# Attention beside an MLP: the order of the value products and the MLP's matmuls

## The diff under test

In `attention` of the tensor engine the call `values(i, d)` stands ahead of the loop over the unit's MLP groups, where it stood behind the loop and the row sums. Nothing else differs.

```diff
@@ -569,6 +569,7 @@
                 p, m_, nm = unit(i, d)
                 if d + 1 < nunits(i):
                     scores(i, d + 1)
+                values(i, d)
                 for k in groups(i, d):
                     if i > 0:
                         cur = fbank(k)
@@ -578,7 +579,6 @@
                 if p > 0:
                     for h in heads_summed(m_, nm):
                         row_sum(i, p - 1, h, 13 - cur)
-                values(i, d)
 
         def fold_queries():
             pe.wait_ge("iA1", 16)
```

## What the kernel has to compute

```python
D_MODEL = 1024; BATCH = 16; SEQ = 4096; N_HEADS = 8; KV_LORA = 128; D_FF = 4096

h = rmsnorm(x, g_mix)
z = h @ w_in        # pool channels, query latent, key/value latent, rotary key, gates
a = pool_mixer(u_pool, ...)
bm = mla_mixer(c_q, c_kv, k_rope_in, ...)
#   sc = (qn . k_nope + qr . k_rope) * scale, causal
#   p  = softmax(sc);  o = p @ v;  o @ w_proj
x = x + (gate_a * a + gate_b * bm) @ w_out
hm = rmsnorm(x, g_mlp)
x = x + square(relu(hm @ w_mlp_in)) @ w_mlp_out
out = rmsnorm(x, g_final)
```

## Baseline

| | before |
|---|---|
| time, median of 3 runs | 5090.73 us |
| lowest, highest | 4667.21, 5101.84 us |
| profiled execution, own time | 4654.21 us |
| its span (slowest core; all cores 4634.3 to 4653.1) | 4653.1 us |
| TensorE matmul (PE) busy | 4451.2 us, 96% |
| VectorE (DVE) busy | 2861.6 us, 61% |
| ScalarE (ACT) busy | 2297.4 us, 49% |
| mean granted TensorE clock, share of full speed | 0.985 to 0.988 |

### Profiler output for the unedited kernel

How to read it: one execution, slowest core, us unless ns; L and a number is a source line. 1 busy time by engine, 2 the same in 40 slices (tenths; PEclk the granted TensorE clock), 3 DMA queues, 4 the chain that set the end, 5 groups by cost and what they waited for, 6 DMA issues and landing times.

```text
span 4653.1 us, 59611 instructions; the slowest of 8 cores (4634.3 to 4653.1 us)
## 1 busy us (share of the span) xinstructions
PE 4451.2 (96%) x21448; PEld 1888.4 (41%) x21448; DVE 2861.6 (61%) x3820; ACT 2297.4 (49%) x3054; POOL 83.2 (2%) x160
## 2 busy tenths in 40 slices
PE   5899999999999999999999999999999999999998
PEld 2334443444434444434444444444444443444333
DVE  5645556566666676676636465666666666776661
ACT  4352635446365374475434445363644645646532
POOL 1010100000000000000000000000000000000000
PEclk9999999999999999999999999999999999999999
DMA  8786665554443422422444343433334233232233
GB/s 155 176 153 171 143 167 139 129 161 124 140 121 112 161 67 93 156 82 68 162 146 159 132 161 118 165 109 133 114 101 155 96 116 114 90 118 86 82 109 131
DMA packets 143713, 594.84 MB, mean 128 GB/s; under 512 B 16320, under 2 KB 16320, under 8 KB 137280
## 3 DMA queue, kind: packets, MB, share of 16 engines
q1 hardware_dynamic: 120960, 511.01, 32.8%
q0 software_dynamic: 22464, 80.03, 10.6%
HBM read 609.13 MB, written 61.87 MB: 144 GB/s over the span
## 4 chain that ended last, share of the span: by engine, by line
PE 84%; DVE 9%; ACT 3%; issue 2%; DMA 1%; SPq 0%; DVEq 0%; ACTq 0%; POOLq 0%
PE ps L492 20%; PE ps L507 19%; PE ps L545 10%; PE ps L523 9%; PE ps L429 7%; PE ps L530 6%; PE ps L374 4%; PE ps L476 4%; PE ps L464 2%; DVE h L884 2%; DVE wsum L956 1%; PE ps L441 1%; DVE rt L915 1%; DVE pooled L960 1%; ACT PT L731 1%
## 5 line engine op out<-in xcount | busy, mean ns | idle before, releaser
L731 ACT ACTIVATE PT<-ps 128x1024 bf16<-128x1024 f32 (+3 forms) x1152 | 1034.1, 950 | 705.5 <-PE ps L530 699.7
L1045 DVE TENSOR_TENSOR es<-es,PT 128x1024 f32<-128x1024 f32 (+3 forms) x1032 | 1159.4, 1123 | 99.1 <-ACT PT L731 73.9
L492 PE MATMUL ps<-h,ring 128*128 128x512 bf16 x4096 | 956.3, 386 | 16.0 <-ACT nrstd L687 9.0
L507 PE MATMUL ps<-fT,ring 128*128 128x512 bf16 x4096 | 934.0, 380 | 5.2 <-ACT rs L716 3.3
L523 PE MATMUL ps<-qabs,ckvn 128*128 128x512 bf16 (+3 forms) x2304 | 560.9, 365 | 55.6 <-ACT PT L731 55.5
L492 PEld LDWEIGHTS ps<-h,ring 128*128 128x128 bf16 x4096 | 381.8, 99 | 565.9 <-issue 155.6
L507 PEld LDWEIGHTS ps<-fT,ring 128*128 128x128 bf16 x4096 | 378.6, 98 | 529.4 <-issue 111.6
L545 PE MATMUL ps<-PT,ckvtok 128*128 128x512 bf16 (+3 forms) x2304 | 554.0, 363 | 0.4 <-DVE PT L1020 0.4
L1076 DVE TENSOR_TENSOR fT<-rb 128x512 bf16<-128x512 f32 x256 | 177.2, 692 | 595.7 <-ACT rb L742 595.7
L680 ACT ACTIVATE sq<-xb 128x1024 bf16<-128x1024 f32 x192 | 201.8, 1053 | 601.4 <-DVE xb L1082 352.8
L476 PE MATMUL ps<-h,ring 128*128 128x512 bf16 x2048 | 450.2, 380 | 9.1 <-DMA ring<-wst 5.9
(11 more groups left out here) (98 smaller groups left out, 2878.4 us busy)
## 6 DMA issues: line engine op xcount, KB each, us to landing
ring<-wsc SPq DMA_DIRECT2D x720, 512.0 KB, 3.5
ring<-wst POOLq DMA_DIRECT2D x144, 512.0 KB, 6.4
xb<-x SPq DMA_DIRECT2D x32, 2048.0 KB, 10.1
out<-xb SPq DMA_DIRECT2D x16, 2048.0 KB, 10.3
wsc<-ring SPq DMA_DIRECT2D x48, 512.0 KB, 5.6
posi<-pos SPq DMA_DIRECT2D x16, 256.0 KB, 4.2
wsc<-stg SPq DMA_DIRECT2D x6, 512.0 KB, 5.2
A4s<-A POOLq DMA_DIRECT2D x4, 512.0 KB, 20.6
```

The lines of the kernel that those rows point to most:

```text
L492: m = e.matmul(out=bank(b), lhsT=sl[:, 8 * (k % 2) + kc, :], rhs=h2[:, kc, :], start=(kc == 0), stop=(kc == 7))
L507: m = e.matmul(out=bank(b), lhsT=sl[:, 8 * (r % 2) + kc, :], rhs=fT[:, 8 * r + kc, :], start=(r == 0 and kc == 0), stop=(r == 3 and kc == 7))
L731: act.at(e.activation(out=PT[u % NPT][:, :, off:512], in_=ps[:, 2 * x:2 * x + 2, off:512], func=AF.Exp, scale=SCALE), "s_pe", n.of("s_pe", ...
L1045: dve.at(e.tensor_tensor(out=es[:, :, off:512], in0=es[:, :, off:512], in1=P[:, :, off:512], op=ALU.add), "es_dve", n.of("es_dve", before) ...
```

## Expected

The prediction took the kernel to be bound by TensorE (96% busy). Copy waits of 21 us and mask waits of 7 and some 3 us made 31 us on 4667.21 us, forecast as 4700 us, range 4655 to 4765.

## Measured

The edit cost 2.1% of the run time.

| | before | after |
|---|---|---|
| fastest executions of the first comparison | 4667.21, 4676.05 us | 4754.64, 4772.82 us |
| ratio, 95% interval | | 1.0206 [1.0159, 1.0253] |
| executions with all cores at a granted clock of 0.984 or more, same chip | 4652.2 us (middle of five, 4650.59 to 4652.89) | 4725.2 us (one) |
| TensorE idle before the value products (L545), slowest core | 0.4 us | 71.7 us |
| TensorE busy, slowest core | 4451.2 of 4653.1 us | 4461.9 of 4724.2 us |

What follows compares the result with a forecast made beforehand.

Steps and rivals of the forecast that it cites:

- Nothing is gained at the scores: Score products in attention: their 55.6 us wait for the previous unit's exponentials keeps the same cover, so nothing comes back.
- The cover falls from the MLP to the next unit's scores, and VectorE works in order: Before the value products: cover falls from nearly 1.90 us a group to 0.70 us (shortest scores) or 1.4 (full).
- The copy, 21 us: Copy emptying the value banks at pair borders: free 1.9 to 2.3 us after the group, against 1.4; 30 waits.
- The mask, 10 us: Causal mask on diagonal units: 1.54 us against 0.70 in 8 units, 7 us; some 3 us more behind residual additions.
- Chunk 0, which has no MLP beside it, keeps its order: Attention of the first chunk: without an MLP its order was claimed unchanged, and no wait was added for it.
- The sum is the new waits alone: Whole kernel: no instruction added or removed; new waits for copy and mask sum to 31 us, all on TensorE's path.
- The danger that the prediction named: VectorE further behind: all 45 borders wait 1.2 us, 120 diagonal units 0.5 us; 114 us, 4780 us; over 2% slower: 0.12.

## Afterwards

### Why the prediction was wrong: the queue ahead of the mask was taken too short

(A chunk is 512 positions; beside its attention runs the MLP of the chunk before, in 64 groups of matmuls. A unit is two blocks of 128 keys for a pair of heads, and the last two units of a pair lie on the causal diagonal. Chunks 0 and 8 begin a sequence and have two units to a pair.)

The prediction said 4700 us, from 31 us of new waits on the 4667.21 us of before, within 2%. The kernel lost 73 us (4725.2 against 4652.2 us, all cores at full clock), a ratio of 1.0206 [1.0159, 1.0253] in the first comparison. The main cause, shown: TensorE, which paces the kernel, stands 71.7 us before the value products, 0.4 us before the change, because the mask (47.3 us by name) and the copy that empties the value banks (24.4 us) are late in VectorE's queue, and the MLP's matmuls that used to cover them now come after. With VectorE's masks and copies issued earlier, and TensorE's new order kept, the waits fell to 21.7 us and the kernel took 4675.63 and 4679.43 us: 46 to 50 of the 73 us came back.

- *Nothing is gained at the scores.* Right. The move was to leave their wait for the exponentials as it was; it went from 55.6 to 55.0 us. With the values ahead in the inner units alone the ratio was 1.0017 [0.9985, 1.0049].
- *The cover falls from the MLP to the next unit's scores, and VectorE works in order.* Right. The scores cover 0.7 us ahead of a pair's first diagonal unit, and the mask waited behind what VectorE still had. The Trainium skill, PSUM — Partial Sum Buffer, section Engine vs sequencer instructions, calls the queues of ScalarE and VectorE strictly first in, first out. By that rule, the trace agrees: in a diagonal unit of chunk 5 the exponentials were done by 1429.94 us, VectorE stood idle for 1.25 us until the square could start at 1431.63, and the mask began at 1432.90, after the square and a norm product that stood ahead of it.
- *The copy, 21 us: 30 waits of 0.7 us, behind groups 31 and 47.* Nearly right: 24.4 us in 39 waits of at most 0.8 us. The trace has, where a pair has more than two units, 0.83 and 0.60 us at these two borders, and 0.47 us at group 15, where none was expected.
- *The mask, 10 us: 8 units behind a square, and some 3 us behind residual additions.* This step failed. Square alone measured 4.9 us in 8 waits and residual addition alone 3.7 in 12; those two were sized well. Missing was all else that VectorE's program puts between one group's end and the next mask: products of the next chunk's norm (0.74 us each) behind a square (11.8 us of waits) or without one (2.4), the quotient of the pair before (1.22 us; 13.5 us of waits, up to 3.1 at once, in the chunks with the shortest pairs, where the copy can stand in the same queue), the rest 3.1. Together 39.4 us behind chunk 0, against 10. The prediction took this queue from one unit of the last of the 16 chunks, which has a single group and no quotient, and beside which no norm of a next chunk is made.
- *Chunk 0, which has no MLP beside it, keeps its order.* Not quite, but it cost no more waiting: the norm sum of the next chunk and the row sums sit in its loop, and the values passed them. In the chunk's stretch of core 1 the waits before the values rose from 0.4 to 7.9 us, and those before the norm sum fell from 6.4 to 1.2, before the row sums from 4.4 to 2.3, before the scores from 5.5 to 4.7.
- *The sum is the new waits alone.* Not quite. On the slowest core the span grew by 71.0 us (4653.1 to 4724.2): TensorE's time without a matmul by 60.4 (201.9 to 262.3), as other waits, those of chunk 0 among them, fell by some 11 while the values' rose by 71.3, and its busy time by 10.7 (4451.2 to 4461.9). With the values ahead in the inner units alone the busy time was 4452.3 us. Part of the 10.7 goes with the clock: the mean of the eight cores' granted clocks went from 0.9863 to 0.9848, which makes an estimated 7 us of 4720. The granted clock in chunk 8, core 6, by stretches of 20 us (busy time of each engine, then PEclk, DMA share and GB/s), in the trace of 4725.2 us after the change:

```profile
2380.00:2400.00 20.00, 16.93 (x78) 7.49 (x77) 12.45 (x18) 8.98 (x16) 0.00 (x0) 0.90 0.40 142
2400.00:2420.00 20.00, 17.70 (x81) 7.58 (x80) 3.50 (x7) 4.13 (x6) 0.00 (x0) 0.93 0.49 175
2420.00:2440.00 20.00, 17.16 (x79) 7.57 (x78) 6.36 (x9) 2.49 (x4) 0.00 (x0) 0.92 0.31 106
```

before it:

```profile
2380.00:2400.00 20.00, 19.79 (x100) 9.30 (x100) 7.05 (x10) 1.81 (x3) 0.00 (x0) 1.00 0.43 148
2400.00:2420.00 20.00, 17.63 (x81) 7.84 (x82) 4.10 (x8) 3.20 (x4) 0.00 (x0) 1.00 0.39 132
2420.00:2440.00 20.00, 19.89 (x98) 9.37 (x99) 12.49 (x20) 11.48 (x18) 0.00 (x0) 1.00 0.44 146
```

and with the values ahead in the inner units alone:

```profile
2380.00:2400.00 20.00, 19.71 (x94) 8.72 (x95) 3.17 (x4) 4.53 (x7) 0.00 (x0) 0.91 0.32 109
2400.00:2420.00 20.00, 17.70 (x76) 7.65 (x75) 7.98 (x15) 4.01 (x7) 0.00 (x0) 0.91 0.36 122
2420.00:2440.00 20.00, 20.00 (x97) 9.22 (x96) 6.10 (x9) 4.79 (x8) 0.00 (x0) 1.00 0.46 144
```

After the change the clock is 0.90 to 0.93 there and 1.00 on this core before, but the kernel whose values wait only 0.4 us in all has 0.91 in two of the three stretches, and core 1 of the kernel before has 0.93 in the third. So the trace does not show that the waits bring the clock down, and where the rest of the 10.7 us comes from stays open.

The danger that the prediction named, that VectorE runs further behind than one stretch shows, was the right one and was given too little: it was priced at 114 us and 0.12, and something between came true.

### What to carry to other kernels

When work of the pacing engine is moved ahead of what covered it, list for every unit what the engines that it waits for have in their queues in between, from their own program, over all shapes of unit and every side job (norms, quotients, copies); one unit of the trace gives the durations, not the queue. Then look at the other engine: moving the mask and the copy ahead of the side jobs there gave back 46 to 50 of the 73 us without touching TensorE. And where two results of one queue are waited for in turn, the releaser's name in the profile says which came last, not what taking it away would be worth (47.3 us by the mask's name, 25 gained by moving the masks alone).

### What the runs showed of the hardware

VectorE kept the order of its queue even where that left it idle: after the change it stood still for 1.25 us until ScalarE's relu let a square begin, with a mask next but one behind that square. The mask's exponentials had been done for 1.7 us when the square began (1429.94 to 1431.63).

The granted clock dipped to 0.90 to 0.93 for three stretches of 20 us in chunk 8 after the change. With the values ahead in the inner units alone, where they waited 0.4 us in the whole span, it dipped to 0.91 in two stretches of that chunk, so no link with the waits is shown.
